# Distance tables moved behind the first chunk of values, bank-by-bank waits in the attention projection, head 7's scores issued earlier

### Which function is being tuned?

```python
qkv = (x @ w_qkv).reshape(B, S, N_GROUPS, 3, HEADS_PER_GROUP, HEAD_DIM)
for g in range(N_GROUPS):
    tbl = rel_bias[:, g * HEADS_PER_GROUP:(g + 1) * HEADS_PER_GROUP]
    o, lse = dilated_group_attention(qkv[:, :, g, 0], qkv[:, :, g, 1], qkv[:, :, g, 2],
                                     tbl, WINDOWS[g], DILATIONS[g])   # softmax(q k / sqrt(128) + bias[distance]) v
    outs.append(o)
    lses.append(lse)
alpha = jax.nn.softmax(jnp.stack(lses), axis=0)
o = jnp.sum(alpha[..., None] * jnp.stack(outs), axis=0)
return o.reshape(B, S, ATTN_OUT_WIDTH) @ w_o
```

### Which lines change?

The two middle steps of the order's last line are moved; the table's product and addition go behind the first chunk, into other banks; the projection waits for its two banks one at a time, and the first unit of a V chunk goes through its matmuls row tile by row tile; and the low part that stood inside head 7's softmax is left to the W step.

```diff
@@ attention_order
-            s(6), a(0), t(6), a(1), ("H", 0, 0), s(7), o(6), w(0), w(1), t(7), w(2), o(7)]
+            s(6), a(0), s(7), t(6), a(1), o(6), ("H", 0, 0), w(0), t(7), w(1), w(2), o(7)]
@@ SplitAttention.tensor
-            def tensor(self, pe, i, banks, norm):
+            def tensor(self, pe, i, banks, norm, bank_free):
                 for n in range(4):
                     u = self.first + 4 * i + n
                     pe.wait_ge(S_("low_parts"), u + 1)
+                    if n == 0:
+                        bank_free(0)
+                    if n == 2 and self.chunks[i][0] == "K":
+                        bank_free(1)
...
-                        for k in (2 * n, 2 * n + 1):
+                        tiles = [(k, t) for k in (2 * n, 2 * n + 1) for t in range(TT)]
+                        if n == 0:
+                            tiles.sort(key=lambda kt: kt[1])
+                        for k, t in tiles:
                             w0 = k % 2 * 512
-                            for t in range(TT):
-                                for x_part, w_part in ((1, 0), (0, 0), (0, 1)):
...
+                            if (n, k, t) == (0, 0, 1):
+                                bank_free(1)
+                            for x_part, w_part in ((1, 0), (0, 0), (0, 1)):
...
@@ block.vector
             n_mix0.vector_scale(dve)
-            dve.wait_ge(S_("neg_in"), 16)
-            dve.wait_ge(S_("tables"), 1)
-            v.tensor_tensor(wtab[0:HEADS, :, :], ps[0:HEADS, 0:3, 0:WLEN], negm[0:HEADS, :, :], ALU.add).then_inc(S_("table"), 1)
-
+            low_parts(dve, qkv0.at(0, NPARTS))
+            n_mix0.evacuate(dve, 1)
             dve.wait_ge(S_("cond_tanh"), 1)
...
-            low_parts(dve, qkv0.at(0, NPARTS))
-            n_mix0.evacuate(dve, 1)
...
                 if kind in "VK":
                     low_parts(dve, qkv0.at(CHUNK[(kind, h, g)], 7))
+                    if CHUNK[(kind, h, g)] == 0:
+                        dve.wait_ge(S_("neg_in"), 16)
+                        dve.wait_ge(S_("tables"), 1)
+                        v.tensor_tensor(wtab[0:HEADS, :, :], ps[0:HEADS, 3:6, 0:WLEN], negm[0:HEADS, :, :], ALU.add).then_inc(S_("table"), 1)
...
-                    if h == HEADS - 1:
-                        low_parts(dve, p_mix0.first + 2)
@@ block.tensor
-            pe.wait_ge(S_("rel_in"), 32)
-            for g in range(GROUPS):
-                last = mm(ps[0:HEADS, g, 0:WLEN], relb[0:BUCKETS, HEADS * g:HEADS * (g + 1)], onehot[0:BUCKETS, g, :], True, True)
-            last.then_inc(S_("tables"), 1)
...
-            pe.wait_ge(S_("table"), 1)
...
-                    if unit >= 2:
-                        pe.wait_ge(S_("proj_out"), unit - 1)
-                    qkv0.tensor(pe, CHUNK[(kind, a, g)], (unit % 3, (unit + 1) % 3), n_mix0)
+
+                    def bank_free(n):
+                        if unit + n >= 3:
+                            pe.wait_ge(S_("proj_out"), unit + n - 2)
+
+                    qkv0.tensor(pe, CHUNK[(kind, a, g)], (unit % 3, (unit + 1) % 3), n_mix0, bank_free)
+                    if unit == 0:
+                        pe.wait_ge(S_("rel_in"), 32)
+                        for t in range(GROUPS):
+                            last = mm(ps[0:HEADS, 3 + t, 0:WLEN], relb[0:BUCKETS, HEADS * t:HEADS * (t + 1)], onehot[0:BUCKETS, t, :], True, True)
+                        last.then_inc(S_("tables"), 1)
```

More of the change, by code:

```diff
@@ L444, in tensor @@
                     if self.chunks[i][0] == "V":
-                        for k in (2 * n, 2 * n + 1):
+                        tiles = [(k, t) for k in (2 * n, 2 * n + 1) for t in range(TT)]
+                        if n == 0:
+                            tiles.sort(key=lambda kt: kt[1])
+                        for k, t in tiles:
                             w0 = k % 2 * 512
-                            for t in range(TT):
-                                for x_part, w_part in ((1, 0), (0, 0), (0, 1)):
[L449 to L454, removed]
+                            if (n, k, t) == (0, 0, 1):
+                                bank_free(1)
+                            for x_part, w_part in ((1, 0), (0, 0), (0, 1)):
+                                last = nc.tensor.matmul(ps[:, banks[t], :], hparts[:, x_part, k, t * P:(t + 1) * P],
+                                                        parts[:, u % NPARTS, w_part, w0:w0 + 512],
+                                                        start=k == 0 and x_part == 1, stop=k == KT - 1 and w_part == 1)
+                                if frees:
+                                    last.then_inc(S_("chunk_used"), 1)
+                                    frees = False
                     else:
```

### What did one profiled run look like?

The page is one execution under the profiler, slowest core; times in us unless marked ns, Lnnn a source line. Parts: engine busy times, 40 slices in busy tenths (PEclk is TensorE's granted clock), DMA queues, the critical chain, the costliest instruction groups (busy, mean ns, idle before and its releaser), DMA issues.

```text
span 1406.1 us, 19176 instructions
## 1 busy us (share of the span) xinstructions
PE 1321.2 (94%) x7808; PEld 1136.3 (81%) x7808; DVE 917.6 (65%) x1409; ACT 683.7 (49%) x1060; POOL 65.4 (5%) x105
## 2 busy tenths in 40 slices
PE   7999999898999999989999999999988989999997
PEld 5899988777788887977888886777778987688885
DVE  4444543346888856676888877655987655666665
ACT  4444444344666655665666754253421114454553
POOL 1000000001000001000000000022022100000000
PEclk9999999999999999999999999999999999999999
DMA  9644334536555557437555545223440003655551
GB/s 362 249 153 163 120 120 142 211 134 243 183 181 180 179 187 276 151 120 285 179 192 199 199 175 215 93 88 120 145 130 1 2 1 120 240 180 180 186 202 61
DMA packets 31525, 230.16 MB, mean 164 GB/s; under 512 B 11168, under 2 KB 14624, under 8 KB 18512
## 3 DMA queue, kind: packets, MB, share of 16 engines
q1 hardware_dynamic: 25712, 218.27, 43.3%
q10 hardware_dynamic: 4720, 7.02, 1.4%
q0 software_dynamic: 1008, 3.67, 0.7%
HBM read 225.50 MB, written 3.44 MB: 163 GB/s over the span
## 4 chain that ended last, share of the span: by engine, by line
PE 80%; DVE 12%; ACT 5%; issue 2%; DMA 0%; POOL 0%; ACTq 0%; POOLq 0%; DVEq 0%
PE ps L407 17%; PE ps L579 14%; PE ps L197 11%; PE ps L458 10%; PE ps L411 9%; PE ps L546 5%; PE ps L449 5%; PE ps L518 4%; DVE parts L315 3%; PE ps L490 2%; ACT parts L311 1%; DVE arena L1479 1%; PE ps L2014 1%; ACT arena L1087 1%; DVE arena L1815 1%
## 5 line engine op out<-in xcount | busy, mean ns | idle before, releaser
L315 DVE TENSOR_TENSOR parts<-ring,parts 128x1024 fp32r<-128x1024 f32 x354 | 432.5, 1226 | 286.5 <-ACT parts L311 216.5
L311 ACT ACTIVATE parts<-ring 128x1024 fp32r<-128x1024 f32 x354 | 373.5, 1057 | 308.1 <-PE ps L411 105.5
L407 PE MATMUL ps<-hall,parts 128*128 128x512 f32 x1120 | 398.1, 399 | 8.9 <-DVE parts L315 3.9
L411 PE MATMUL ps<-hall,parts 128*128 128x256 f32 x1120 | 316.5, 283 | 0.0
L579 PE MATMUL ps<-parts 128*128 128x512 f32 x1128 | 263.9, 393 | 12.2 <-DVE parts L346 10.0
L407 PEld LDWEIGHTS ps<-hall,parts 128*128 128x128 f32 x1120 | 212.7, 190 | 60.9 <-issue 8.0
L579 PEld LDWEIGHTS ps<-parts 128*128 128x128 f32 x1128 | 211.1, 189 | 62.5 <-DVE parts L346 15.8
L411 PEld LDWEIGHTS ps<-hall,parts 128*128 128x128 f32 x1120 | 214.6, 192 | 0.0
L197 PE MATMUL ps<-arena 128*128 128x128 f32 (+2 forms) x1238 | 166.4, 294 | 22.9 <-DMA arena<-in_rel_bias 7.1
L197 PEld LDWEIGHTS ps<-arena 128*128 128x128 f32 (+1 forms) x1238 | 154.8, 196 | 32.2 <-issue 13.1
L458 PE MATMUL ps<-hall,parts 128*128 128x256 f32 x1152 | 140.4, 284 | 0.7 <-ACT arena L1051 0.7
(11 more groups left out here) (213 smaller groups left out, 1045.4 us busy)
## 6 DMA issues: line engine op xcount, KB each, us to landing
ring<-in_W SPq DMA_DIRECT2D x100, 2048.0 KB, 8.0
arena<-distance_tables SPq DMA_DIRECT2D x8, 384.0 KB, 7.6
gains<-in_gains POOLq DMA_DIRECT2D x5, 512.0 KB, 7.5
ring<-in_W SPq DMA_DIRECT2D x4, 512.0 KB, 8.9
arena<-in_gate_w ACTq DMA_DIRECT2D x1, 2048.0 KB, 10.2
matrices<-arena ACTq DMA_DIRECT2D x8, 256.0 KB, 2.8
x<-in_x SPq DMA_DIRECT2D x1, 1024.0 KB, 5.7
gates<-in_ada_gate_b POOLq DMA_DIRECT2D x2, 512.0 KB, 6.4
```

The costliest lines, as they stand in the source:

```text
L311: return nc.scalar.activation(unit_weights(n, 0, weights), weights, ACT.Copy)
L315: return nc.vector.tensor_tensor(unit_weights(n, 1, weights), weights, unit_weights(n, 0, weights), ALU.subtract)
L407: last = nc.tensor.matmul(ps[:, b, :].rearrange("p (a b) -> p a b", a=2), w[:, 0, :], hparts[:, :, k, :], start=k == 0, stop=False)
L411: last = nc.tensor.matmul(ps[:, b, 0:S], w[:, 1, :], hparts[:, 0, k, :], start=False, stop=k == KT - 1)
```

### What were the times without the change?

| | |
|---|---|
| Median of 3 runs | 1407.1 us (1404.86 to 1410.55) |
| The profiled execution's own time | 1408.05 us |
| Its span | 1406.1 us |
| TensorE busy (PE) | 1321.2 us, 94% |
| VectorE busy (DVE) | 917.6 us, 65% |
| ScalarE busy (ACT) | 683.7 us, 49% |
| Chain that ended last | PE 80%, DVE 12%, ACT 5% |
| First chunk of values on PE | 14.03 us; the second and third 11.17 us each |

### What was expected?

TensorE was taken to set the pace, busy 94% of the changed stretch. The start's -1.8 us and the tail's loss of about 0.9 us gave about -0.9 us net, 1406.3 us, range 1402.0 to 1410.0.

### What happened to the run time?

The edit cost 0.52% of the run time.

| | before | after |
|---|---|---|
| Median of 13 runs each | 1410.55 us (1404.86 to 1415.34) | 1416.2 us (1408.71 to 1422.13) |
| Ratio after / before | | 1.0052, 95% interval 1.0035 to 1.0068 |
| Profiled execution's own time, and span | 1408.05, 1406.1 us | 1412.61, 1410.8 us |
| First K chunk starts on TensorE | 55.58 us | 56.77 us |
| Head 6's scores start | 270.67 us | 271.40 us |

The kernel became slower by half a per cent, about 7 us by the ratio. The profiled pair is 4.7 us apart, and 3.2 us of that are there by the fourth projection unit, so most of that loss lies in the attention stage, where the change acts. The profiled execution after is the third fastest of its 13, so its trace shows less of the loss than the median does.

What follows compares the result with a forecast made beforehand.

Steps and rivals of the forecast that it cites:

- The first chunk starts about 1.0 us earlier: Start: VectorE begins the normalized low halves at about 15.1 instead of 16.1 us, so the first chunk starts 1.0 us earlier.
- the tables cost 2.0 us behind it: Start: table matmuls (4.00 us) move behind the first chunk and cost TensorE about 2.0 us at twice the cold-start speed.
- the bank-by-bank waits give 2.8 us: Start: waiting bank by bank takes away TensorE's 2.1 and 0.7 us of waits on ScalarE's copies.
- the rows named for it: Start: the matmuls of the later chunks, cited as suggesting that the tables run at twice their cold-start speed.
- the strongest way to the other side: Front: tables reach SyncE some 22 us later, the fourth chunk's load comes late and stalls TensorE 3 us, giving 1409.5 us.
- The front's sum of -1.8: Start of the kernel: -1.0 + 2.0 - 2.8 = -1.8 us.
- ScalarE's order makes the tail lose 0.9 us: Tail: head 7's exponentials precede head 6's transpose copies; first projection unit at about 293.7 against 292.77 us, about 0.9 lost.
- 283.4 said: Tail: head 6's transpose copies on ScalarE start near 283.4 us instead of 279.8.
- The centre of 1406.3 us: Whole kernel: forecast time of 1406.3 us, inside the spread of the runs; chance of staying within 0.5% 0.91.
- the gain forecast: Whole kernel: net of the start's gain and the tail's loss, about -0.9 us.
- The upper end of the range: Whole kernel: 1410.0 us, the top of the range; chance of slower by over 0.5% 0.04.

Runs made afterwards that it cites:

- the front alone: The whole change without its tail (order of heads 6 and 7 and the low part in head 7's softmax as before), against the kernel before: 1412.51 us, 1.0024.
- the tail alone: Only the new order of heads 6 and 7 and the low part moved to the W step, on the kernel before: 1413.06 us, ratio 1.0030.

### Why was the prediction wrong?

The main cause of the slowdown is two new waits, both made by one engine going through its list in order. In the front, SyncE issued the fourth weight chunk's load behind the distance tables, at 43.20 us instead of 31.12, and TensorE stood 2.52 us before the first K chunk. In the tail, ScalarE did head 7's exponentials before it copied head 6's transposes, and TensorE stood 3.81 us in the midst of them, with part of the work behind that stop at a low clock. The whole change measured 1.0052 of before. With the load moved ahead of the tables it measured 1.0027, with the copies moved ahead of the exponentials 1.0000, and with both 0.9971.

Point by point:

- **The first chunk starts about 1.0 us earlier; the tables cost 2.0 us behind it; the bank-by-bank waits give 2.8 us.** These held. The start moved from 17.15 to 16.22 us, the tables took 2.10 us, and no wait for ScalarE's projection copies is left in front. With the load out of the way the first K chunk started at 53.51 us against 55.58 before, a gain of 2.07 us where the sum said 1.8. That the tables would take half of their 4.00 us came true, but the rows named for it don't show it: the later chunks took 11.17 us against 14.03, which is no factor of two.
- **The late load was named only as the strongest way to the other side, at 3 us, and left out of the sum.** This step failed. The wait was 2.52 us. The prediction put the table 22 us later, but did not follow the queue behind it to a time at which the load lands. The rows of before would have given one. The table was written at 12.55 us there, so 22 us later is about 34.5; the eight reads took 6.3 us to issue, and a load took 8.0 us in the median. That makes 48.8 us plus the landing of the write, and ScalarE began on this chunk at 49.55. So any landing time above about 0.8 us, an estimate from these rows, made the chunk late; the write took 1.88 us, and the load 11.19. The front's sum of -1.8 was in truth +0.7 at head 6's scores in the trace after, and +0.5 with the front alone changed.
- **ScalarE's order makes the tail lose 0.9 us.** The wait was right: the copies started at 283.9 us (283.4 said), and against head 6's scores the first projection unit started 1.05 us later. The size failed. That 0.9 was met so closely is in part luck of one trace: with the same stop the unit started 3.95 us later with the tail alone changed, and 4.15 with the load moved ahead. And the sum ended at the start of that unit. Its twelve matmuls then took 4.42 us, where 24 of them took 5.73 before, and by the fourth unit the tail had lost 2.5 us in the trace after (36.3 us from head 6's scores, 33.9 before), 5.3 with the tail alone and 5.6 with the load moved.
- **What the sum lacked in the tail is TensorE's clock.** The prediction counted waits, and no change of rate after them. In the trace after, the granted clock is 1.00 up to the stop and 0.61 in the `ada` product behind it, so most of it ran at the lower of the two levels, 1.2 and not 2.4 GHz. With the copies moved ahead the clock stays at 1.00 and the same product takes 1.92 instead of 3.10 us. So taking the stop away gave back more than the stop: 4.7 us by the fourth unit (36.3 to 31.7 us from head 6's scores), of which 3.5 are the stop and 1.2 this product. Before the change this stretch had a low clock too (the product took 2.79 us, behind a stop of 4.14). So against before the clock's price in the trace after is mainly the first unit's 1.5 us. With the tail alone, where the low stretch behind the stop was longer (0.52 from 284 to 293 us), the work between the stop and the first unit took 2.9 us more than that. The Trainium skill states under "What's actually happening" of "TensorE: Matmul & The Clock Gate" that the default state is throttled and that activity releases it. The 0.61 behind the stop and the 1.00 from 288.1 to 291.9 us, behind the product, agree.
- **Range and centre.** The centre of 1406.3 us stood on a median of three runs of before, 1407.1; thirteen runs gave 1410.55. Of the 9.9 us by which the forecast missed, 3.4 are that shift of the base, about 5.7 the change by the medians, and 0.8 the gain forecast. The upper end of the range allowed for the late load alone, at 1409.5 us, and not for both losses together.

The granted clock of the stretches around the tail, after (first fence) and with the copies moved ahead (second); columns are the window, its length, TensorE's busy time, granted clock, share of the DMA engines and GB/s:

```profile
271.00:284.00 13.00, 7.38 (x48) 1.00 0.75 285
284.90:288.10 3.20, 3.20 (x18) 0.61 0.00 0
...
294.50:299.00 4.50, 4.45 (x14) 0.65 0.14 58
```

```profile
273.60:283.50 9.90, 7.57 (x49) 1.00 0.81 309
283.50:285.50 2.00, 2.00 (x18) 1.00 0.61 254
...
292.00:296.60 4.60, 4.60 (x14) 0.63 0.08 32
```

The last line of each is the first projection unit: it ran at the low clock in both, behind the 2.62 us in which ScalarE and VectorE make its parts after head 6's value product. In the kernel before those parts were made earlier and the unit ran at 1.00. This remaining cost of the new order was left as it is.

What stays open is the time behind the attention. The profiled pair differs by 4.7 us and the timed runs by about 7, and of the 4.7 some 1.5 us lie behind the fourth projection unit. Some of the gap between 4.7 and 7 may be the tail, which took 3 us longer in two other traces with the same stop; for the timed runs that isn't shown. From that unit to the first matmul of line 407, the next large product, all seven kernels took 24.5 to 24.8 us. From there to the end it was 1077.1 us before, 1078.3 after, 1078.7 with both edits, and up to 1081.9 in the others, one trace each. These differences do not follow the two waits; but a further cost of 1 or 2 us there isn't excluded, even though both edits together bring the time below before.

### What carries over to other kernels?

When a producer is moved later, follow everything that stands behind its consumer in that consumer's queue: here a small table carried a 2 MB load with it that had nothing to do with it. When two steps are swapped in an order that several engines share, check for each engine which wait now stands in front of which work; TensorE wanted head 7's scores early, ScalarE wanted head 6's copies first, and separate orders gave both. Price a new stop of TensorE with the work that then runs at the low clock, and not by its length alone.

### What did the runs show of the hardware?

- The low clock came after quite short pauses, but the length of a pause did not settle it. A pause of 3.81 us was followed by a granted clock of 0.61, one of 2.62 us, with a first unit behind it, by 0.65; after pauses of 1.20, 0.74 and 0.31 us with work between them it stayed at 1.00. But the 2.52 us ahead of the first K chunk were followed by 1.00 in the whole change, and 2.44 us at the same place by 0.53 with the copies moved ahead. The same 2.68 us in head 4's transposes were followed by a low spell in five kernels (0.72 from 200 to 206 us before and after) and by 1.00 in the two with the load moved. Before the change head 7's scores began at 0.55 behind two short groups of two-column matmuls, with no pause above 0.35 us from the low `ada` product on.
- How long the clock stays low differs too: after the whole change the value product behind the stop took 2.25 us, with the tail alone 3.80, with the load moved 3.99.
- A small write landed by what was queued with it. SyncE waited 11.1 us for the table's write before, among the first weight loads, and the write took 1.88 us after, when those had landed. The load behind the eight table reads took 11.19 us, where the median of such loads is 8.2 us.
- ScalarE did not take the waiting copies ahead of the exponentials although their data lay ready at 280.7 us. The Trainium skill, "TensorE: Matmul & The Clock Gate", section "Architectural detail: the array is 16× 32×32, not 1× 128×128", calls ScalarE's queue strict FIFO; the start of the copies at 283.91 us, behind the exponentials, agrees.
